# Decoder layer on eight cores: four buffers for the gate results on their way to DRAM, and other lengths in the planner that orders the units

### What is the reference?

```python
S, D, D_FF = 2048, 1024, 4096      # 8 query heads, 2 KV heads, 8 index heads of 64
z = x @ w_in                       # B_gate, C_gate, u | q, k, v | qi, ki, wi | gates
y_a = b_gate * causal_depthwise_conv3(c_gate * u)
I[t, s] = sum_h wi[t, h] * relu(qi[t, h] . layer_norm(ki[s])) * scale     # causal
sel = top_k(I, 256)                # each query keeps 256 keys
y_b = softmax(q . k[sel] / 8) @ v[sel]
m = sigmoid(gate_a) * (y_a @ P_a) + sigmoid(gate_b) * (y_b @ P_b)
h = layer_norm(ALPHA * x + m @ w_o)
out = layer_norm(ALPHA * h + relu(h @ w_up) ** 2 @ w_down)
```

### What was edited?

Two things. The gate results get four buffers (`sgs`) instead of two, with a semaphore for each; the two new ones lie at 174 and 178 KB of SBUF. The waits of the gate units, of their loads and of the first convolution units follow. And the lengths in `parts_of` and the delays in `Plan` are changed to other values, so that the order of units on all engines and the PSUM banks are worked out anew. The instructions themselves are the same.

```diff
--- before.py
+++ after.py
@@ -319,20 +319,20 @@
 
 
 def mm(n):
-    return n / 2400 + 0.004
+    return n / 2400 + 0.005
 
 
 def act_us(n):
-    return 0.17 + n / 1200
+    return 0.09 + n / 1200
 
 
 def dve_us(n):
-    return 0.16 + n / 960
+    return 0.08 + n / 960
 
 
 def evict_us(n, packed=1):
 
-    return act_us(n), 0.16 + n / (960 * packed)
+    return act_us(n), 0.08 + n / (960 * packed)
 
 
 def parts_of(u):
@@ -402,7 +402,7 @@
         if i >= 6:
             after.append(("pool", ("bis", i - 4, NIT - 1)))
             after.append(("dve", ("mask", i - 4)))
-        part("dve", dve_us(ix_cols(i, kc)) + 0.3, after, frees=[("sacc", i, kc)])
+        part("dve", dve_us(ix_cols(i, kc)) + (0.25 if kc == n_kc(i) - 1 else 0.02), after, frees=[("sacc", i, kc)])
     elif kind == "range":
         part("dve", 1.7, [("dve", ("ixe", u[1], kc)) for kc in range(n_kc(u[1]))])
     elif kind == "bis":
@@ -411,8 +411,8 @@
         after = [("pool", ("bis", i, it - 1)), ("dve", ("range", i))]
         if it == 0 and i >= 4:
             after += [("pe", ("mk", i - 2, j0)) for j0 in range(0, i - 1, 8)]
-        part("dve" if i % 2 else "act", 0.30 + n / (960 if i % 2 else 1200) + 0.1, after)
-        part("pool", 1.1 if it < NIT - 1 else 1.6, [("dve" if i % 2 else "act", u)])
+        part("dve" if i % 2 else "act", 0.15 + n / 960 if i % 2 else 0.30 + n / 1200, after)
+        part("pool", 1.2 if it < NIT - 1 else 1.7, [("dve" if i % 2 else "act", u)])
     elif kind == "mask":
         part("dve", 0.3 + 0.6 * 0.128 * (u[1] + 1), [("pool", ("bis", u[1], NIT - 1))])
     elif kind == "mk":
@@ -426,7 +426,7 @@
         n = at_cols(m, j)
         after = [("any", ("q", hp, m)), ("any", ("k", j // 4)), ("pe", pv_before(m, hp, j))]
         masked = [("any", ("mk", i, j0)) for i in range(max(2, 4 * m), 4 * m + 4) for j0 in range(0, i + 1, 8)]
-        part("dve", 0.2 + n / 960, [("act", u), ("dve", ("const",))] + masked)
+        part("dve", 0.12 + n / 960, [("act", u), ("dve", ("const",))] + masked)
         part("pe", mm(n) + 0.02, after, take=[u + (0,), u + (1,)])
         part("act", act_us(2 * n), [("pe", u), ("pe", pv_before(m, hp, j))], frees=[u + (0,), u + (1,)])
     elif kind == "pv":
@@ -438,9 +438,9 @@
     elif kind == "dn":
         _, m, hp = u
         n = 4 * m + hp
-        part("dve", 1.8, [("pe", ("pv", m, hp, 4 * m + 4 - GROUP)), ("dve", ("ym", (n - 1) // 4, (n - 1) % 4))])
+        part("dve", 1.85, [("pe", ("pv", m, hp, 4 * m + 4 - GROUP)), ("dve", ("ym", (n - 1) // 4, (n - 1) % 4))])
     elif kind == "ym":
-        part("dve", 0.75, [("dve", ("dn",) + u[1:])], frees=[("acc",) + u[1:] + (g,) for g in range(2)])
+        part("dve", 0.62, [("dve", ("dn",) + u[1:])], frees=[("acc",) + u[1:] + (g,) for g in range(2)])
     elif kind == "cw":
         j = u[1]
         part("pool", 1.0, all_on("pe", gates_all()) if j < 2 else [("pe", ("cb", j - 2, 3))], lag=2.0, mb=0.75)
@@ -448,14 +448,14 @@
         j, m = u[1:]
         n = 4 * j + m
         last, back = ((n - 1) // 4, (n - 1) % 4), ((n - 2) // 4, (n - 2) % 4)
-        part("pe", 8 * mm(512), [("pool", ("cw", j))] + ([("pe", ("cb",) + last), ("sp", ("gs", 7, 3)), ("sp", ("gs", 7, 2)), ("pe", ("ixb", 15, 3, 7))] + all_on("pe", ixa_all(2) + ixa_all(3)) if kind == "cc" else [("pe", ({"cu": "cc", "cb": "cu"}[kind], j, m))]), take=[u])
+        part("pe", 8 * mm(512), [("pool", ("cw", j))] + ([("pe", ("cb",) + last), ("sp", ("gs", 7, 0)), ("sp", ("gs", 7, 1)), ("sp", ("gs", 7, 2)), ("sp", ("gs", 7, 3)), ("pe", ("ixb", 15, 3, 7))] + all_on("pe", ixa_all(2) + ixa_all(3)) if kind == "cc" else [("pe", ({"cu": "cc", "cb": "cu"}[kind], j, m))]), take=[u])
         if kind == "cc":
             part("any", evict_us(512), [("pe", u), ("act", ("cu",) + back), ("dve", ("cb",) + back), ("dve", ("cu",) + last)], frees=[u])
         elif kind == "cu":
-            part("dve", 0.9, [("pe", u), ("any", ("cc", j, m)), ("dve", ("cu",) + last)], frees=[u])
+            part("dve", 0.72, [("pe", u), ("any", ("cc", j, m)), ("dve", ("cu",) + last)], frees=[u])
             part("act", 0.72, [("dve", u), ("dve", ("cb",) + back)])
         elif kind == "cb":
-            part("dve", 2.2, [("pe", u), ("act", ("cu", j, m))], frees=[u])
+            part("dve", 2.4, [("pe", u), ("act", ("cu", j, m))], frees=[u])
     elif kind == "pre":
         n = PRE.index(u[1:])
         part("pool", 1.0, [("pool", ("bis", 3 + 3 * n // 10, 3 * n % 10))], lag=2.0, mb=0.5)
@@ -471,10 +471,10 @@
     elif kind in ("ga", "gb"):
         dc, m = u[1:]
         n = GATE_AT[dc, m]
-        part("pe", 8 * mm(512), [("pool", ("gw", dc)), ("pool", ("xl", m)), ("sp", ("gs", (n - 2) // 4, (n - 2) % 4))], take=[u])
-        part("act", act_us(512), [("pe", u), ("sp", ("gs", (n - 2) // 4, (n - 2) % 4))], frees=[u])
+        part("pe", 8 * mm(512), [("pool", ("gw", dc)), ("pool", ("xl", m)), ("sp", ("gs", (n - 4) // 4, (n - 4) % 4))], take=[u])
+        part("act", act_us(512), [("pe", u), ("sp", ("gs", (n - 4) // 4, (n - 4) % 4))], frees=[u])
     elif kind == "gs":
-        part("sp", 0.55, [("act", ("ga",) + u[1:]), ("act", ("gb",) + u[1:])], lag=2.0, mb=0.28)
+        part("sp", 0.55, [("act", ("ga",) + u[1:]), ("act", ("gb",) + u[1:])], lag=4.0, mb=0.28)
     elif kind == "gl":
         dc, m = u[1:]
         q = MERGE_AT[dc, m]
@@ -491,22 +491,22 @@
         n = MERGE_AT[dc, m]
         after = [("sp", ("load", "w_p")), ("pe", ("pp",) + before(MERGE, n, 1))] + [("dve", ("ym", m, hp)) for hp in range(4)] + [("dve", ("cb", j, m)) for j in range(4)]
         part("pe", 8 * mm(512), after, take=[u + (0,), u + (1,)])
-        part("dve", 1.38, [("pe", u), ("sp", ("gl", dc, m))], frees=[u + (0,), u + (1,)])
-        part("pool", 1.28, [("dve", u)] + (all_on("dve", at_all("sc", [2])) if m == 0 else [("dve", ("cb", 3, 2)), ("dve", ("cb", 3, 3))] if m < 3 else all_on("pe", at_all("sc", [3]))))
+        part("dve", 1.2, [("pe", u), ("sp", ("gl", dc, m))], frees=[u + (0,), u + (1,)])
+        part("pool", 1.34, [("dve", u)] + (all_on("dve", at_all("sc", [2])) if m == 0 else [("dve", ("cb", 3, 2)), ("dve", ("cb", 3, 3))] if m < 3 else all_on("pe", at_all("sc", [3]))))
     elif kind == "xr":
         part("sp", 0.55, [("act", ("ln", u[1] - 3)), ("sp", ("load", "lnp1"))], lag=2.0, mb=0.5)
     elif kind == "wo":
         t = u[1]
         part("pe", 16 * mm(512), [("sp", ("load", "w_o"))] + [("pool", ("pp", dc, t // 4)) for dc in range(NCH)], take=[u + (0,), u + (1,)])
-        part("dve", 2.95, [("pe", u), ("sp", ("xr", t)), ("act", ("ln", t - 2))], frees=[u + (0,), u + (1,)])
+        part("dve", 2.8, [("pe", u), ("sp", ("xr", t)), ("act", ("ln", t - 2))], frees=[u + (0,), u + (1,)])
     elif kind == "ln":
         t = u[1]
-        part("pool", 1.0, [("dve", ("wo", t))])
-        part("dve", 0.16, [("pool", u)])
-        part("act", 1.24, [("dve", u), ("sp", ("lh", t - 3)), ("act", ("nb", t - 3))] + all_on("dve", ym_all()))
+        part("pool", 1.15, [("dve", ("wo", t))])
+        part("dve", 0.28, [("pool", u)])
+        part("act", 1.16, [("dve", u), ("sp", ("lh", t - 3)), ("act", ("nb", t - 3))] + all_on("dve", ym_all()))
     elif kind == "lh":
-        part("dve", 1.23, [("act", ("ln", u[1])), ("sp", ("load", "lnp1"))])
-        part("pool", 2.35, [("dve", u)])
+        part("dve", 1.3, [("act", ("ln", u[1])), ("sp", ("load", "lnp1"))])
+        part("pool", 2.45, [("dve", u)])
         part("sp", 0.55, [("pool", u)], lag=2.0, mb=0.5)
     elif kind == "nb":
         part("act", 1.03, [("pool", ("lh", u[1])), ("pe", ("hT", u[1] - 2))] + all_on("pe", merge_all(["pp"], [0])))
@@ -526,19 +526,19 @@
         part("pe", 8 * mm(512), [("sp", ("wup", g * 8 + f // 4)), ("pe", ("down", g - 1, 2))] + [("any", ("hT", 4 * g + t)) for t in range(4)], take=[u])
         n = g * NF + f
         part("act", act_us(512), [("pe", u), ("dve", ("up", (n - 3) // NF, (n - 3) % NF))] + (all_on("pe", merge_all(["pp"])) if n < 3 else []), frees=[u])
-        part("dve", 0.45, [("act", u)] + ([("pe", ("down", g - 1, t)) for t in range(4)] if g else all_on("pool", merge_all(["pp"]))))
+        part("dve", 0.42, [("act", u)] + ([("pe", ("down", g - 1, t)) for t in range(4)] if g else all_on("pool", merge_all(["pp"]))))
     elif kind == "hr":
         t = u[1]
         part("sp", 0.55, [("act", ("l2", t - 3))] if t > 2 else [("sp", ("lh", t))] + all_on("act", [("ln", x) for x in range(NT)]), lag=2.0, mb=0.5)
     elif kind == "down":
         _, g, t = u
         part("pe", 64 * mm(512), all_on("dve", [("up", g, f) for f in range(NF)]) + all_on("sp", [("wdn", q) for q in range(8)]), take=[u + (0,), u + (1,)])
-        part("dve", 2.95, [("pe", u), ("sp", ("hr", 4 * g + t)), ("act", ("l2", 4 * g + t - 2))], frees=[u + (0,), u + (1,)])
+        part("dve", 2.8, [("pe", u), ("sp", ("hr", 4 * g + t)), ("act", ("l2", 4 * g + t - 2))], frees=[u + (0,), u + (1,)])
     elif kind == "l2":
         t = u[1]
```

(32 more changed lines are left out.)

### Where does the old version spend its time?

How to read it: one execution, slowest core, us unless ns; L and a number is a source line. 1 busy time by engine, 2 the same in 40 slices (tenths; PEclk the granted TensorE clock), 3 DMA queues, 4 the chain that set the end, 5 groups by cost and what they waited for, 6 DMA issues and landing times.

```text
span 1187.5 us, 18960 instructions; the slowest of 8 cores (1176.5 to 1187.5 us)
## 1 busy us (share of the span) xinstructions
PE 1092.2 (92%) x5845; PEld 469.1 (40%) x5845; DVE 665.8 (56%) x1200; ACT 538.4 (45%) x734; POOL 341.1 (29%) x798
## 2 busy tenths in 40 slices
PE   4998878779999888999998799999999999999996
PEld 2444323224333333333333344444444444444442
DVE  1367657478467589777884879723422432243233
ACT  1468765787687844666540444520231023003200
POOL 6267655464143441000232675400000000000000
PEclk9999789789999979999999899999999999999998
DMA  9635779686375735302448585861342244124011
GB/s 144 100 55 71 90 102 148 141 126 150 100 161 142 149 83 133 100 18 99 150 157 272 194 264 214 289 243 71 107 172 78 89 143 159 71 71 178 1 36 54
DMA packets 33347, 152.07 MB, mean 128 GB/s; under 512 B 4960, under 2 KB 5216, under 8 KB 26976
## 3 DMA queue, kind: packets, MB, share of 16 engines
q1 hardware_dynamic: 26352, 115.57, 28.2%
q0 software_dynamic: 6896, 35.28, 20.7%
HBM read 152.55 MB, written 54.53 MB: 174 GB/s over the span
## 4 chain that ended last, share of the span: by engine, by line
PE 77%; issue 7%; DMA 5%; DVE 4%; POOL 4%; ACT 3%; DVEq 0%; POOLq 0%; ACTq 0%; SPq 0%
PE psum L832 39%; PE psum L989 19%; PE psum L927 6%; PE psum L894 4%; PE psum L912 3%; PE psum L963 3%; PE psum L883 2%; DMA g_scr<-sgs 2%; ACT ptile L1064 1%; DMA xr<-x 1%; DMA w_gs<-w_g 1%; DMA xT<-x_t 1%; POOL tk L1474 1%; POOL tk L1472 1%; DVE sgr L1374 1%
## 5 line engine op out<-in xcount | busy, mean ns | idle before, releaser
L832 PE MATMUL psum<-mT,wup 128*128 128x512 bf16 x1024 | 223.6, 379 | 0.4 <-ACT rt L1118 0.4
L989 PE MATMUL psum<-w_dn,upT 128*128 128x512 bf16 x1024 | 221.7, 379 | 0.0
L1064 ACT ACTIVATE ptile<-psum 128x1024 bf16<-128x1024 f32 (+3 forms) x160 | 135.5, 892 | 57.3 <-PE psum L912 57.2
L989 PEld LDWEIGHTS psum<-w_dn,upT 128*128 128x128 bf16 x1024 | 100.2, 98 | 120.8
L832 PEld LDWEIGHTS psum<-mT,wup 128*128 128x128 bf16 x1024 | 99.7, 98 | 119.0 <-issue 0.5
L1118 ACT ACTIVATE rt<-psum 128x512 bf16<-128x512 f32 x128 | 75.7, 596 | 150.1 <-PE psum L832 146.9
L1429 POOL TENSOR_SCALAR mv<-mv 128x1 f32<-128x1 f32 (+1 forms) x36 | 13.6, 378 | 441.2 <-DVE mv L1145 421.0
L1401 DVE TENSOR_TENSOR upT<-rt 128x512 bf16<-128x512 bf16 x128 | 62.0, 492 | 123.6 <-ACT rt L1118 123.6
L832 PE MATMUL psum<-xT,w_gs 128*128 128x512 bf16 x512 | 125.3, 390 | 4.4 <-DMA w_gs<-w_g 4.2
L1280 DVE TENSOR_SCALAR_CACHE_REDUCE junk<-score,tk 128x512 bf16<-128x512 f32 (+6 forms) x70 | 107.8, 1540 | 30.0 <-POOL tk L1476 19.0
L1302 DVE TENSOR_TENSOR ptile<-ptile,maskT 128x1024 bf16<-128x1024 bf16 (+3 forms) x160 | 98.5, 644 | 29.3 <-ACT ptile L1064 29.3
(11 more groups left out here) (115 smaller groups left out, 1369.9 us busy)
## 6 DMA issues: line engine op xcount, KB each, us to landing
wup<-w_up_b SPq DMA_DIRECT2D x32, 1024.0 KB, 4.9
g_scr<-sgs SPq DMA_DIRECT2D x32, 512.0 KB, 4.0
sgr<-g_scr SPq DMA_DIRECT2D x32, 512.0 KB, 4.7
w_up_b<-w_up POOLq DMA_DIRECT2D x16, 512.0 KB, 8.5
w_dn_b<-w_down POOLq DMA_DIRECT2D x16, 512.0 KB, 7.9
w_dn<-w_dn_b SPq DMA_DIRECT2D x8, 1024.0 KB, 10.8
xr<-x SPq DMA_DIRECT2D x16, 512.0 KB, 5.4
h_scr<-nn SPq DMA_DIRECT2D x16, 512.0 KB, 5.2
```

Source lines behind the costliest of these rows:

```text
L832: i = nc.tensor.matmul(p, w(c), x[:, c, :], start=(c == 0), stop=(c == n - 1))
L989: i = nc.tensor.matmul(b.f32, k.upT[f][:, t * 128:(t + 1) * 128], k.w_dn[f // 4][:, f % 4, half * 512:(half + 1) * 512], start=(f == 0), s ...
L1064: nc.scalar.activation(out=k.ptile[:, a % RING, :, 0:n], in_=ps.both(u + (0,), n), func=AF.Exp, scale=0.125).then_inc(*done.on(("exp", m, ...
```

### How fast was the old version?

| | |
|---|---|
| time, median of 3 runs | 1190.32 us (1188.85 to 1197.36) |
| profiled execution, its own time | 1188.65 us |
| its span on the slowest core | 1187.5 us (all cores 1176.5 to 1187.5) |
| TensorE busy | 1092.2 us, 92% |
| VectorE / ScalarE / GpSimd busy | 665.8 / 538.4 / 341.1 us |
| DMA | 152.07 MB, mean 128 GB/s |
| gate stores | 32 of 512 KB, median 4.0 us to landing |

### What was predicted before the run?

The prediction took the tensor engine and the holes its instruction order leaves as the bound. Gains of 8 + 2 + 1 + 2 = 13 us off 1190.3 gave 1177 us, between 1163 and 1194.

### Did it help?

Change in run time: +0.74%.

The changed kernel takes 1199.95 us (median of 12 runs) against 1190.51 us of the kernel before: ratio 1.0074, 95% interval 1.0059 to 1.0088. It is slower by 9 us, where 13 us less were forecast. The profiled execution took 1197.29 us, its span on the slowest core (core 6 again) is 1196.0 us. The cores lie further apart than before: 1172.4 to 1196.0 us against 1176.5 to 1187.5. In one of the 12 runs the cores of one die had a low granted clock and took 1351 to 1362 us; ratios and the times judged here are of runs without that, on both sides.

What follows compares the result with a forecast made beforehand.

Steps and rivals of the forecast that it cites:

- the large store wait: Gate store issued at 193 us held ScalarE 12.07 us; of the 11.5 us TensorE hole, about 8 us would be won.
- the clock behind it: Matmuls after that wait, run while the clock had fallen to 0.50, would give 2 us more.
- the smaller waits: Other ScalarE waits for gate stores, 3.6 us together, were worth perhaps 1 us, since ScalarE isn't the limit.
- the term for the new order: Lengths agreeing better with the trace would close small holes from 100 to 750 us: 2 us gain, spread about 9.
- The terms for the buffers: Four gate buffers let indexer evictions go on for two more gate tiles: 8, 2 and 1 us of gain.
- The warning that the busy queue behind the wait would give part of it back: Queue busy at 200 us remains, so part could return as a wait for weights, which had cost 4.2 us.
- The strongest way to the other side: New order brings a 12 us in-order-queue transfer wait before 750 us, old one partly gone: 1200 us; over 1% slower: 0.13.

### Why was the prediction wrong?

The prediction put 1177 us: 8 us for the large store wait, 2 us for the clock behind it, 1 us for the smaller waits, and 2 us for the order that the new lengths make, with a spread of 9 us. Measured were 1199.95 us against 1190.51, 0.74% slower.

**The step that failed is the term for the new order.** It was put at 2 us of gain and is a loss of some 19. With four buffers and the old lengths and delays in the planner the kernel took 1177.7 us (ratio 0.9917 to the kernel before), with the new ones as well 1.0074: they cost 1.6%, 19 us of 1190. With two buffers the same new values cost 5 us (1.0045). The prediction reasoned that the new lengths agree better with the trace, "0.60 us for a 512-column gate eviction", and that this makes a better order. The example says the opposite: the old formula gives 0.17 + 512/1200 = 0.60 us, the new one 0.52, and the trace of the kernel before has a median of 597 ns:

```profile
L1090 ACT ACTIVATE sgs<-psum x64: 574/597/602, 171.4 to 425.1; 128x512 f32<-128x512 f32 x64
```

What the new lengths are nearer to is the distance from start to start of evictions that follow each other without a wait (a median of 0.92 us for 1024 columns in that trace, against 0.94 by the new formula and 1.02 by the old), with longer delays between engines in return. Whether the new values are truer as a whole wasn't measured. Either way, that truer lengths give a faster order was a premise that no row bore out.

**The main cause is that the new order loses 22 us on the slowest core, and it does so in two places of about equal size.** Against the same four buffers with the order of before (span 1174.0 us), the changed kernel (1196.0) starts the last matmul of the indexer 10.5 us later (402.3 against 391.8) and needs 11.6 us more from there to the first matmul of the down projection (396.3 against 384.7). The rest is equal. The second loss is on every core (13.9 us on average). The first depends on the core (from 6 us earlier to 11 us later than the same core in the order of before, 3.9 us later on average), but the time is that of the slowest.

- *The attention runs out of fill work.* The attention alternates between TensorE, ScalarE and VectorE, and gate, convolution and merge tiles fill TensorE's holes. The new order places the last of these tiles at attention step 123 of 160; before they lasted until step 159. At 600 to 660 us TensorE was then busy 48.5 us of 60, ScalarE's waits for its score matmuls rose from 57.2 to 75.7 us over the run, and the granted clock was 0.84 on average from 620 to 660 us: it fell to the lower of its two levels three times between 619 and 640 us, the first time right after TensorE had waited 1.9 us for VectorE. In the kernel before it was 1.00 through the last 40 us of the attention. The Trainium skill, "TensorE: Matmul & The Clock Gate", section "A second HAM failure mode: psum-queue depth-cycling", tells of a clock that goes to and fro where TensorE is idle briefly but often between groups of matmuls; this trace agrees, with 0.84 against 1.00. Holding 24 merge tiles back to stand between the last attention steps brought 0.8% back (1188.0 us), with the clock at 1.00 and TensorE busy 19.66 of 20 us.
- *The gate tiles are bunched while the queues are full.* The new order issues five gate stores from 183.8 to 207.6 us and five from 242.3 to 267.1; the old one, with four buffers too, spreads the same fives over 30 and 44 us. Meanwhile GpSimd's queue converts w_up and w_down. A store that lands in 2.6 us at best took up to 29.7 us, longer than four buffers can cover at that pace: ScalarE waited 17.4 us for stores (15.7 before, with two buffers), and TensorE 5.4 us for one of those evictions. With 28 of the 32 conversion transfers of w_up and w_down left out (and the merge tiles still held back), the stores landed in 2.6 us by the median, the waits were gone, and the new order reached its last indexer product at 379.7 us, 2.7 us ahead of the old order under the same condition. So in this stretch the order is harmful only together with the crowded queues; in two runs the end then came 1 to 3 us behind the old order's, where it had been 12.5 us behind.

**The terms for the buffers were right, as a sum.** They were 8 us for the large wait, 2 for the clock and 1 for the smaller waits, 11 us. With the program's buffers changed and every engine's order left as it was, the kernel took 1175.5 us, 12.5 us faster (ratio 0.9895), and TensorE's busy time from 200 to 300 us rose from 81.4 to 92.4 us. The warning that the busy queue behind the wait would give part of it back was half right. It named a wait for weights, and the longest of those grew by 1 us only (4.2 to 5.2); what came back came as other waits for the same stores. At the end of the indexer it was most of the gain, 10.5 of 13.6 us.

**The strongest way to the other side was named, and its time was met by luck.** It said that a new order brings transfers and gate tiles together differently and that a new wait of 12 us arises in an in-order queue before 750 us: 1200 us. The measured time is 1199.95, but by half of that mechanism. The waits were for stores, none was longer than 8.0 us on the slowest core, and that stretch makes 10 of the 22 us. The other half, an attention tail without fill, was not thought of. The chances also passed this way over: 1200 us is 0.8% slower, so it falls under "within 1%" (0.35) and not under "slower by over 1%" (0.13), and the range ended at 1194. A change that reorders every engine can lose as much as it gains, and 9 us of spread was too little for it.

**Cores of a pair came apart.** In 11 runs of the changed kernel the cores (0,1), (2,3), (4,5) and (6,7) ended 8 to 27 us apart, 15.7 us on average, and cores of different pairs 9.7 us; in pair (0,1) core 1 was always the late one, in the others now one, now the other. In 13 later runs of the kernel before the average within a pair was 6.7 us. The time is that of the slowest core, so this matters: the fastest core of a run ended at 1176.5 us on average with the change and at 1175.4 in those runs of before, so the loss against the kernel before is in the late cores. With the merge tiles held back the pairs were 13.9 us apart, and without the conversions as well only 2.6 us (3.7 with the order of before). The Trainium skill, "HBM Reference", section "Specifications (TRN2)", says that the two cores of a pair share the bandwidth of one HBM domain. The pairing and its vanishing with the traffic agree with that, but no run here had one core of a pair idle, so that the shared memory is the reason is argued, not shown.

**What stays open.** With merge tiles held back, the stretch from the last indexer product to the first down product is still 4 us longer than in the order of before (388.5 against 384.7), and 7 us longer without the conversions. Which of the changed lengths and delays makes the planner take the fill early wasn't tried, nor what the 14 evictions that moved from ScalarE to VectorE cost by themselves. Why the same new values cost 5 us with two buffers and 19 with four is not shown either.

### What carries over to other kernels?

When a change touches the inputs of a static scheduler, cost it as two changes: the edit with the order frozen, and the new order. Frozen, this one gave 12.5 us where the rows had foretold 11; the reordering took 22 us back. Before saying that new lengths are closer to the trace, work out one of them by both formulas. For an order, ask first what fills the slow chain's holes at its very end, and count it in the built order; this planner takes the first ready tile of its list and doesn't save any for later. And size a ring of buffers by the landing time under the traffic of that stretch (29.7 us here, not the median of 4 to 6) over the interval at which the order fills it.

### What did the runs show of the hardware?

The same 512 KB store landed in 2.6 us (median) with most conversions left out and in up to 29.7 us while conversions ran, at a mean DMA rate of only 142 GB/s from 150 to 300 us on that core. Leaving out 28 of those conversions, which no engine waits for at that time, took 8 us off the kernel even in the order where ScalarE never waits for a store; 6.6 us of it, on the average core, were gained before the last indexer product. And 40 us in which TensorE worked in short groups, with waits of up to 2.0 us between them, were granted a mean clock of 0.84, where 1.00 was granted once merge tiles stood between the groups.
